# Starting the first projection from a transposed, unnormalised input

**Profiler page.** The page is one execution under the profiler, slowest core; times in us unless marked ns, Lnnn a source line. Parts: engine busy times, 40 slices in busy tenths (PEclk is TensorE's granted clock), DMA queues, the critical chain, the costliest instruction groups (busy, mean ns, idle before and its releaser), DMA issues.

```text
span 1213.0 us, 27990 instructions
## 1 busy us (share of the span) xinstructions
PE 891.5 (73%) x12510; PEld 638.6 (53%) x12510; DVE 338.6 (28%) x867; ACT 186.4 (15%) x470; POOL 28.6 (2%) x34
## 2 busy tenths in 40 slices
PE   6999998787665757575757989677757666666665
PEld 5666764664544535454545565655545444444453
DVE  1376454232121212121214562421202121111111
ACT  3323432010000000000003352111001000000000
POOL 2121000000000000000000000000000000000000
PEclk9999998999888888888889999799979798988788
DMA  9846135899999999999999742899999999999995
GB/s 398 331 165 243 70 139 208 340 407 425 429 428 430 427 429 430 427 429 427 430 427 429 297 175 79 317 411 428 427 429 427 428 428 428 430 426 430 428 430 250
DMA packets 31148, 440.79 MB, mean 363 GB/s; under 512 B 3584, under 2 KB 3712, under 8 KB 4480
## 3 DMA queue, kind: packets, MB, share of 16 engines
q1 hardware_dynamic: 30528, 438.32, 86.3%
q10 hardware_dynamic: 576, 1.83, 0.4%
HBM read 439.09 MB, written 1.05 MB: 363 GB/s over the span
## 4 chain that ended last, share of the span: by engine, by line
DMA 54%; PE 35%; DVE 5%; ACT 3%; issue 2%; SPq 1%; DVEq 0%; ACTq 0%
DMA side<-weights 45%; PE PS L456 11%; DMA ring<-weights 8%; PE PS L797 7%; PE PS L787 5%; PE PS L464 2%; PE PS L767 2%; DVE side L1194 1%; PE PS L807 1%; PE PS L491 1%; PE PS L526 1%; SPq L289 1%; ACT side L1013 1%; DVE scr L1194 1%; DVE st L1408 1%
## 5 line engine op out<-in xcount | busy, mean ns | idle before, releaser
L787 PE MATMUL PS<-ring,probT 128*32 128x128 f32 x5120 | 172.5, 294 | 78.4 <-DMA ring<-weights 70.7
L787 PEld LDWEIGHTS PS<-ring,probT 128*32 128x32 f32 x5120 | 153.0, 119 | 96.8 <-DMA ring<-weights 82.7
L787 PE MATMUL PS<-side,probT 128*32 128x128 f32 x3072 | 125.3, 330 | 87.6 <-DMA side<-weights 82.4
L787 PEld LDWEIGHTS PS<-side,probT 128*32 128x32 f32 x3072 | 108.3, 134 | 111.6 <-DMA side<-weights 102.0
L456 PE MATMUL PS<-ring,side 128*128 128x512 f32 (+1 forms) x352 | 148.2, 574 | 2.4 <-ACT side L920 1.4
L1194 DVE TENSOR_TENSOR scr<-scr,PS 128x128 f32<-128x128 f32 x64 | 18.4, 288 | 411.4 <-ACT scr L1121 411.4
L1624 DVE COPY probT<-PS 32x256 f32<-32x256 f32 x128 | 54.3, 424 | 189.8 <-PE PS L797 188.9
L456 PEld LDWEIGHTS PS<-ring,side 128*128 128x128 f32 x352 | 65.3, 190 | 70.1 <-issue 69.3
L797 PE MATMUL PS<-side,scr 128*32 128x256 f32 x1024 | 78.6, 457 | 32.0 <-DMA side<-weights 26.8
L797 PE MATMUL PS<-ring,scr 128*32 128x256 f32 x1024 | 71.4, 425 | 24.1 <-DMA ring<-weights 14.2
L1125 ACT ACTIVATE probT<-PS 32x256 f32<-32x256 f32 x128 | 47.8, 374 | 256.6 <-PE PS L797 255.8
(11 more groups left out here) (215 smaller groups left out, 680.7 us busy)
## 6 DMA issues: line engine op xcount, KB each, us to landing
ring<-weights SPq DMA_DIRECT2D x128, 2048.0 KB, 34.5
side<-weights SPq DMA_DIRECT2D x80, 2048.0 KB, 27.2
x<-x_in SPq DMA_DIRECT2D x2, 512.0 KB, 4.1
out<-x SPq DMA_DIRECT2D x2, 512.0 KB, 2.7
TB<-table ACTq DMA_DIRECT2D x1, 973.5 KB, 11.3
SM<-small ACTq DMA_DIRECT2D x1, 732.0 KB, 17.6
TB<-table ACTq DMA_DIRECT2D x1, 64.0 KB, 3.8
SM<-small ACTq DMA_DIRECT2D x1, 20.0 KB, 4.7
```

What stands on the lines that cost most here:

```text
L787: mm = pe.matmul(PS[f * CAP:(f + 1) * CAP, b, up * P:(up + 1) * P], gatherT[:, k, tok], w[:, k, f * P:(f + 1) * P], start=(k == 0), stop=( ...
```

**Timings so far.**

| | us |
|---|---|
| median of 3 runs | 1215.11 (1213.69 to 1215.48) |
| the profiled execution | 1214.79 |
| its span in the profile | 1213.0 |
| PE (TensorE) busy | 891.5 (73%) |
| DVE (VectorE) busy | 338.6 (28%) |
| ACT (ScalarE) busy | 186.4 (15%) |
| share of the last-ending chain: DMA, PE, DVE, ACT | 54%, 35%, 5%, 3% |
| landing of the small table's first 20 KB after its issue | 4.7 |

**Task.**

```python
def rmsnorm(x, gain):
    xf = x.astype(F32)
    y = xf * lax.rsqrt(jnp.mean(xf * xf, axis=-1, keepdims=True) + EPS)
    return (y * gain.astype(F32)).astype(x.dtype)

def even_mixer(h, w_in, lb, ...):          # h = rmsnorm(x, ev_norm)
    proj = h @ w_in
    a_q, a_f, a_i, a_g, b_q, b_kc, b_vc, ... = jnp.split(proj, cuts, axis=-1)
    a_out = hgrn2_mix(a_q, a_f, a_i, a_g, lb, hg_gain)
    ...

def hgrn2_mix(q, f_logit, inp, gate, lb, out_gain):
    z = f_logit.astype(F32)
    log_f = jnp.log(lb + (1.0 - lb) * jax.nn.sigmoid(z))
    k = (1.0 - lb) * jax.nn.sigmoid(-z)
    ...
```

**Modification.** The host passes a second copy of x, transposed (`xT_in`, 1 MB), which is loaded in two halves. VectorE and ScalarE multiply it by the gain alone (`xg`). Chunk 0 is laid out so that each of its four heads is one contiguous piece of 512 KB, loaded and waited for by itself, and TensorE multiplies each piece by `xg`. Meanwhile the tokens' reciprocal roots (`rs`) are worked out from x, put on diagonals (`rs_diag`) and multiplied by a matrix of ones on TensorE, between the third and the fourth head, which spreads them along the free axis of all partitions (`rsT`). VectorE multiplies `xg` by `rsT` to give `hT` for the other chunks, and multiplies chunk 0's result by `rsT` into `probT`, from which ScalarE reads its sigmoids. The 16 turns of x on TensorE are gone, and the loads of the large tables move from the ScalarE queue to the SyncE queue, behind chunk 1.

```diff
--- before.py
+++ after.py
@@ -80,12 +80,12 @@
     ("rw0", KD * NR), ("rw1", KD * NR), ("w2", 2 * 2 * HD)])
 SMALL_FIRST = SMALL["lb"][1]
 TABLE, TABLE_N = columns([
-    ("id", P), ("tri", P), ("ones", P), ("lvl", (LEVELS - 2) * P), ("causal", 2 * P), ("window", 2 * P),
+    ("id", P), ("ones", P), ("tri", P), ("lvl", (LEVELS - 2) * P), ("causal", 2 * P), ("window", 2 * P),
     ("cadd", TT * 16), ("cmul", TT * 16), ("cos", TT * 8), ("sin", TT * 8), ("ccos", 8), ("csin", 8),
     ("iota", CAP), ("rev", N_EXP), ("bd", 4), ("sum", 64), ("fold", 32), ("thr", MAXP - 1)])
-def build(nc, weights, small, table, x_in, out):
+def build(nc, weights, small, table, x_in, xT_in, out):
     F, I32 = mybir.dt.float32, mybir.dt.int32
     ALU, ACT, AX = mybir.AluOpType, mybir.ActivationFunctionType, mybir.AxisListType
     ctx = ExitStack()
@@ -146,6 +146,9 @@
         cat = xn
+        xT = xn[:, :, :].rearrange("p a n -> p (a n)").rearrange("p (k t) -> p k t", k=KD)
+        xg = side[1][:, 0:2048].rearrange("p (k t) -> p k t", k=KD)
+        rsT, rs_diag = scr[:, 0:S], scr[:, S:2 * S].rearrange("p (a t) -> p a t", a=TT)
         kdup = scr[:, 0:TT * 4 * 2 * HD].rearrange("p (a k r d) -> p a k r d", a=TT, k=4, r=2)
         lsum = probT[:, 0, :].rearrange("p (h t) -> p h t", h=HG_H)
         lrest = probT[:, 1, :].rearrange("p (h t) -> p h t", h=HG_H)
@@ -204,7 +207,12 @@
         x_loaded, tables_loaded = [sem(f"x_loaded{t}") for t in range(TT)], sem("tables_loaded")
         ident_loaded, small_loaded = sem("ident_loaded"), sem("small_loaded")
+        xT_loaded = [sem(f"xT_loaded{half}") for half in range(2)]
+        gained_dve, gained_act = sem("gained_dve"), sem("gained_act")
+        rs_spread, rs_turned, rsT_ready = sem("rs_spread"), sem("rs_turned"), sem("rsT_ready")
+        z_first, z_ready = sem("z_first"), sem("z_ready")
         w_landed = [sem(f"w_landed{i}") for i in range(NSLOT)]
+        first_landed = [sem(f"first_landed{h}") for h in range(HG_H - 1)] + [w_landed[0]]
         chunk_done = sem("chunk_done")
         zeroed = sem("zeroed")
         dve_step, act_step, pool_step = sem("dve_step"), sem("act_step"), sem("pool_step")
@@ -281,8 +289,23 @@
         @block.sync
         def _(sp):
+            def first_piece(h):
+
+                a, b = h * CW // HG_H, (h + 1) * CW // HG_H
+                sp.dma_start(ring[:, 0, a:b], weights[0, :, a:b]).then_inc(first_landed[h], 16)
+
+            def xT_half(half):
+                sp.dma_start(xT[:, 4 * half:4 * half + 4, :], xT_in[:, 4 * half:4 * half + 4, :]
+                             ).then_inc(xT_loaded[half], 16)
+
+            xT_half(0)
+            first_piece(0)
+            xT_half(1)
+            first_piece(1)
             for t in range(TT):
                 sp.dma_start(x[:, t, :], x_in[t * P:(t + 1) * P, :]).then_inc(x_loaded[t], 16)
+            first_piece(2)
+            first_piece(3)
             def load(slot, source):
@@ -321,7 +344,10 @@
                 last_of(end)
                 return end
-            for c in range(EV_CHUNKS):
+            for c in range(1, EV_CHUNKS):
+                if c == 2:
+                    sp.dma_start(TB[:, 2 * P:TABLE_N], table[:, 2 * P:TABLE_N]).then_inc(tables_loaded, 16)
+                    sp.dma_start(SM[:, SMALL_FIRST:SMALL_N], small[:, SMALL_FIRST:SMALL_N]).then_inc(tables_loaded, 16)
                 if c >= NRING:
                     sp.wait_ge(chunk_done, c - NRING + 1)
                 load(even_slot(c), weights[c])
@@ -399,7 +425,7 @@
                                    sm("hgg").unsqueeze(1).broadcast_to([P, HG_H, HG_D]),
                                    ALU.mult).then_inc(hgate_gained, 1)
-            pool.wait_ge(hT_turned, 2 * TT * 2 + 1)
+            pool.wait_ge(hT_turned, 2 * TT + 1)
             pool.memset(kT_lo[64:P, :, :], 0.0).then_inc(zeroed, 1)
             pool.wait_ge(zeroed, 12)
             pool.memset(kT_hi[0:64, :, :], 0.0).then_inc(zeroed, 1)
@@ -432,18 +458,13 @@
             def turn_tokens(u, t, half, iters=None):
-                if u == 0:
-                    if t == 0:
-                        pe.wait_ge(ident_loaded, 16)
-                    pe.wait_ge(xn_ready, t + 1)
-                elif u == 2:
+                if u == 2:
                     pe.wait_ge(m_acc[t], iters * 2)
                 else:
                     pe.wait_ge(x_ready, 2 * TT * (u // 2) + 2 * t + half + 1)
-                source = x if u else xn
                 for k in range(4 * half, 4 * half + 4):
                     tr = pe.transpose(PS[:, 2 * t + half, (k % 4) * P:(k % 4 + 1) * P],
-                                      source[:, t, k * P:(k + 1) * P], ident)
+                                      x[:, t, k * P:(k + 1) * P], ident)
                 tr.then_inc(hT_turned, 1)
             def hT_complete(u, t, half):
@@ -461,6 +482,8 @@
                 for h in range(HG_H):
                     for k in range(KD):
+                        if h == 0 and k % 4 == 0:
+                            hT_complete(0, 1, k // 4)
                         mm = pe.matmul(PS[:, bank0 + h // 2, (h % 2) * S:(h % 2 + 1) * S],
                                        w[:, k, h * P:(h + 1) * P], hT[:, k, :],
                                        start=(k == 0), stop=(k == KD - 1))
@@ -573,14 +596,29 @@
                 return project(w, groups[q][4], groups[q][0], n)
-            for t in range(TT):
-                for half in range(2):
-                    turn_tokens(0, t, half)
-            for t in range(TT):
-                for half in range(2):
-                    hT_complete(0, t, half)
-
-            project_T(cols(landed(0)), 4).then_inc(chunk_done, 1)
+            def project_first():
+
+                w = ring[:, 0, :].rearrange("p (h k n) -> p h k n", h=HG_H, k=KD)
+                for h in range(HG_H):
+                    pe.wait_ge(first_landed[h], 16)
+                    for k in range(KD):
+                        if h == 0 and k % 4 == 0:
+                            pe.wait_ge(gained_dve, k // 4 + 1)
+                            pe.wait_ge(gained_act, k // 4 + 1)
+                        mm = pe.matmul(PS[:, 4 + h // 2, (h % 2) * S:(h % 2 + 1) * S], w[:, h, k, :], xg[:, k, :],
+                                       start=(k == 0), stop=(k == KD - 1))
+                    if h == 1:
+                        mm.then_inc(z_first, 1)
+                    if h == 2:
+                        pe.wait_ge(ident_loaded, 16)
+                        pe.wait_ge(rs_spread, TT)
+                        for t in range(TT):
+                            tr = pe.matmul(PS[:, 0, t * P:(t + 1) * P], tb("ones"), rs_diag[:, t, :],
+                                           start=True, stop=True)
+                        tr.then_inc(rs_turned, 1)
+                mm.then_inc(chunk_done, 1)
+
+            project_first()
             project_T(cols(landed(1)), 6).then_inc(chunk_done, 1)
             w = cols(landed(2))
@@ -911,33 +949,39 @@
             def evacuate_hT(u, t):
-                if u == 0 and t == 0:
-                    act.wait_ge(small_loaded, 16)
                 half = 1 - u % 2
-                act.wait_ge(hT_turned, 2 * TT * u + 2 * t + half + 1)
+                act.wait_ge(hT_turned, 2 * TT * (u - 1) + 2 * t + half + 1)
                 g = sm("g%d" % u)
                 for k in range(4 * half, 4 * half + 4):
                     ins = act.activation(hT[:, k, t * P:(t + 1) * P], PS[:, 2 * t + half, (k % 4) * P:(k % 4 + 1) * P],
                                          ACT.Copy, scale=g[:, k:k + 1])
                 ins.then_inc(hT_halves[half], 1)
-            act.dma_start(TB[:, 0:P], table[:, 0:P]).then_inc(ident_loaded, 16)
+            def gain_half(half):
+
+                act.wait_ge(xT_loaded[half], 16)
+                for k in range(4 * half + 2, 4 * half + 4):
+                    ins = act.activation(xg[:, k, :], xT[:, k, :], ACT.Copy, scale=sm("g0")[:, k:k + 1])
+                ins.then_inc(gained_act, 1)
+
             act.dma_start(SM[:, 0:SMALL_FIRST], small[:, 0:SMALL_FIRST]).then_inc(small_loaded, 16)
             act.preload_act_table_set(LN_EXP)
-            norm(0, 0)
-            act.dma_start(TB[:, P:TABLE_N], table[:, P:TABLE_N]).then_inc(tables_loaded, 16)
-            act.dma_start(SM[:, SMALL_FIRST:SMALL_N], small[:, SMALL_FIRST:SMALL_N]).then_inc(tables_loaded, 16)
-            norm(0, 1)
+            act.wait_ge(small_loaded, 16)
+            gain_half(0)
+            act.dma_start(TB[:, 0:2 * P], table[:, 0:2 * P]).then_inc(ident_loaded, 16)
+            gain_half(1)
             act.wait_ge(lb_sub, 1)
             act.activation(s("lbe"), s("lbe"), ACT.Exp).then_inc(lb_exp, 1)
-            for t in range(TT):
-                evacuate_hT(0, t)
+            norm(0, 0)
+            norm(0, 1)
+            act.wait_ge(rs_turned, 1)
+            act.activation(rsT, PS[:, 0, 0:S], ACT.Copy).then_inc(rsT_ready, 1)
```

(41 more changed lines are left out.)

**Effect.** About level: a run takes 0.45% less time than it did.

| | before | after |
|---|---|---|
| median of 20 runs, us | 1215.51 (1212.44 to 1217.77) | 1208.74 (1204.54 to 1214.47) |
| ratio to before | | 0.9955, 95% interval 0.9943 to 0.9967 |
| span of the profiled execution, us | 1213.0 | 1206.6 |
| first projection starts, us | 13.41 | 6.32 |
| chunk 1 done, us | 42.80 | 36.39 |

The account below looks back on a forecast made before the run. The first 43 us were taken as serial, the chain as mostly DMA only from 275.68, its transfers released by TensorE. 7.2 - 0.3 - 0.4 - 0.3 = 6.2 us earlier, less about 0.3, gave 1209.2 us, range 1206.8 to 1212.8.

Parts of the forecast that it names:

- The start of the first product: Program head: TensorE's first projection starts at 6.2 us, 7.2 us earlier, after the first chunk 0 piece and one scaling.
- The slow first microseconds of TensorE: Chunks 0 and 1: their 29.4 us stay, plus 0.3 us for a start without the turns before it.
- The product with ones: Within chunk 0, after the third head: four added records of 128 columns cost about 0.4 us.
- The wait of chunk 1 for the normalised input: Between chunks 0 and 1: hT is whole near 22.4 us, when chunk 0 ends; chunk 1 waits up to 0.3 us.
- From 36 us to the end: After chunk 1: the head start moves later transfers forward whole, less about 0.3 us lost on the way.
- the strongest rival: DMA-bound expert phases end when they did and early contention delays the start: about 1216 us; within 0.2% given 0.09.
- The rival's other half: Program head: contention in the first 20 us delays the start; with the other half, time about 1216 us.
- The extra 1 MB of input: Loads at the program's head: costs 2.4 us of transfer, but chunks still land ahead of use.

**Why the prediction was right, and where its terms were off.**

**The cause.** The kernel is faster because TensorE starts its first projection at 6.32 us instead of 13.41, and most of these 7.1 us are still there at the end: 6.4 us by the two traces, 5.5 (4.0 to 6.9) by the timed runs. It takes two things together: a first product that doesn't wait for the norms, and weights that arrive in pieces. With chunk 0 loaded whole instead of in four pieces, all else as changed, TensorE started at 12.12 and the ratio to the kernel before was 1.0001 (0.9988 to 1.0015). With pieces and transposed input, but the norms worked out ahead of the product, it started at 13.39 and the ratio was 1.0010 (0.9996 to 1.0024). Each half alone leaves the other as the last thing to arrive: the norms, or 3 MB of transfers (both halves of the transposed input and the whole chunk). With the large tables' loads moved and nothing else, the start stayed at 13.41 and the ratio was 1.0011 (0.9994 to 1.0027).

**The start of the first product.** The prediction put it at 6.2, 7.2 us earlier; it was 6.32, 7.09 earlier. The parts of that estimate were less good than its sum. It had the first piece of chunk 0 landing at about 5.5 and a scaling of the input to follow; the piece landed at 6.22, 0.7 us later, and the scaling, which ended at 6.18, was covered by it. That the two errors cancel is luck. The load was the last to arrive, but by 0.04 us only, and the scaling itself had waited until 5.27 for the small table of gains, for which the prediction had no term; a faster load alone would have gained next to nothing. What was late is the first transfer. The prediction took the 4.3 us at which the first 512 KB had landed before; the first half of the transposed input landed at 5.05, and the piece 1.17 us after it, as the 1.2 counted for it. Up to 4.34 us the transfers moved 138 GB/s here and 190 in the kernel before; why they began more slowly is open. Stretches of the trace (bounds, length, busy us of the five engines with their instructions, granted clock, DMA share, GB/s), the changed kernel first:

```profile
0.00:6.00 6.00, 0.00 (x0) 0.00 (x0) 0.69 (x1) 2.01 (x3) 5.00 (x13) 1.00 0.62 209
6.00:12.00 6.00, 5.68 (x18) 4.76 (x19) 0.93 (x3) 2.29 (x6) 1.52 (x3) 1.00 1.00 387
```

and with chunk 0 in one load:

```profile
0.00:6.00 6.00, 0.00 (x0) 0.00 (x0) 0.69 (x1) 1.98 (x3) 5.00 (x13) 1.00 0.64 227
6.00:12.00 6.00, 0.00 (x0) 0.00 (x0) 0.93 (x3) 1.33 (x4) 1.53 (x3) 1.00 0.94 379
```

The bytes moved in the first 12 us are nearly the same (209 and 387 GB/s against 227 and 379), and TensorE starts 5.80 us earlier with the pieces. The split doesn't bring more bytes, it brings the needed 512 KB first. The Trainium skill says in "Perfetto Trace Analysis", section "DMA Optimizations", that splitting transfers may let some of them start sooner and, where the DMA engines are generally idle, the whole task end sooner. Here their busy share was 0.62 up to 6 us and 1.00 in the next six, and the split still paid 5.80 us of start. In "DMA: Bandwidth & Descriptors", section "Why a DMA increments its semaphore by 16 and not by 1", the Trainium skill says that only the full count tells that all data has landed. The kernel with the whole chunk waits for the full count of its one load, and so for all 2 MB; what a smaller count would have given, no run here shows.

**The slow first microseconds of TensorE.** The kernel before took 29.4 us for chunks 0 and 1 and ran slowly at their start. The prediction kept that time and added 0.3 for a start without the turns of x ahead of it. In the two traces the 64 records of chunk 0 took 15.58 us before (29.39 less 13.81) and 15.82 after, 0.24 more. The size was right, but it is smaller than what changes by itself: in two more kernels with the same head they took 16.38 and 16.40 us, and the kernel before with only its tables moved took 14.06 (27.87 less 13.81). See the last section.

**The product with ones, which spreads the tokens' factors over all partitions.** Predicted 0.4 us, measured 0.44 (18.68 to 19.12).

**The wait of chunk 1 for the normalised input.** Predicted up to 0.3 us, and the sum took the 0.3. There was none: the input was whole at 22.01 and chunk 0 ended at 22.58. This term was wrong. The prediction had the input ready at 22.4, when chunk 0 was to end, and took the most that chunk 1 might wait; the input came 0.57 us ahead of its use, and the norms were on their diagonals at 15.28, 3.4 us before the product with ones began.

**From 36 us to the end.** Predicted a loss of 0.3 on the way. TensorE is 6.41 us ahead at chunk 2 and 6.37 at the last combination of the last expert step, so the two traces show next to none; the timed runs, with 5.5 us (4.0 to 6.9), allow none and allow 2.4. The size of this term is not settled. With the tables' loads moved and nothing else, TensorE was 1.52 us ahead at chunk 2, 2.01 at the first gather and 0.19 at the first projection of layer 1, and that kernel was no faster (1.0011): a lead of that size can't be told from what one trace gains or loses in the expert phase. The mechanism, that TensorE's head start moves the loads which it releases, held against the strongest rival, that DMA-bound expert phases would end when they did. With the product of chunk 1 done twice, 13.8 us more work at 36 us, the time rose by 12.9 us by the ratios and 15.0 by the spans, and TensorE's idle time stayed at 310.7 us. With 896 more matmul records put inside the expert phases, TensorE was busy 14.0 us more, the time was that of the changed kernel (0.9958, 0.9941 to 0.9975, against 0.9955), and TensorE's idle time fell from 310.6 to 297.8 us. About the same amount of work costs its whole length ahead of the expert phases and next to nothing inside them. So "bound by DMA" holds for those stretches and not for the program: in the stretch from 276 to 660 us DMA moves 428 GB/s before and after alike, and what counts is when such a stretch begins. Before, and then after (columns as above):

```profile
276.00:660.00 384.00, 251.76 (x4462) 179.00 (x4452) 73.64 (x176) 36.35 (x105) 2.01 (x3) 0.88 1.01 428
```

```profile
276.00:660.00 384.00, 255.72 (x4340) 179.87 (x4332) 77.38 (x200) 37.79 (x110) 2.01 (x3) 0.86 1.01 428
```

**The sum.** 7.09 - 0.24 - 0.44 = 6.41 us by the traces, where the prediction had 6.2 less 0.3. The timed runs gave 1208.74 us against 1209.2 predicted, and by the ratio a gain of 5.5 us against 5.9. The rival's other half, that contention in the first 20 us delays the start, showed little: the piece landed 0.7 us later than counted on, from a cause that is open, and the start came only 0.12 us later because the scaling didn't have to follow the piece. The extra 1 MB of input delayed no later chunk, as TensorE had no gap from 6.32 to 108 us.

**What to carry to other kernels.**

Look at which stage a saving lies in, and not at the share of the whole chain. In this program the chain is mostly DMA, but the loads of the transfer-bound stages are released by the work ahead of them, and that work counted in full, while work added inside those stages cost next to nothing. At a program's start, list what the first product needs in the order of its landing, and cut off both the largest load and the longest arithmetic that need not be there: here a factor per token, which can be applied to the result, and three quarters of the weights. Here cutting off one of the two gained nothing.

**What the runs showed of the hardware.**

The first matmul records of the program run at about half their later rate, for a time that differs from trace to trace. With the changed kernel's head TensorE started at 6.32, 6.25 and 6.13 us in three kernels; between 10 and 11 us it ran 7 records in the first and 4 in the other two. Stretches of 1.5 us (bounds, length, PE busy and records, granted clock, DMA share, GB/s), kernel before:

```profile
13.40:14.90 1.50, 1.49 (x4) 1.00 1.09 464
14.90:16.40 1.50, 1.50 (x5) 1.00 1.03 438
16.40:17.90 1.50, 1.50 (x8) 1.00 1.02 431
17.90:19.40 1.50, 1.50 (x9) 1.00 0.88 375
```

and the same with the tables' loads moved:

```profile
13.40:14.90 1.50, 1.49 (x7) 1.00 0.89 382
14.90:16.40 1.50, 1.50 (x9) 1.00 0.96 401
```

With the norms worked out first, where TensorE began this product at 13.39:

```profile
17.90:19.40 1.50, 1.50 (x5) 1.00 0.89 372
```

Four or five records against nine. In the first two kernels TensorE started its turns at 8.3 and its product at 13.41, and the fast rate came three microseconds apart, which is the 1.5 us between 29.39 and 27.87; one trace of each can't say whether the moved tables had a part in it. With the norms first, the slow rate lasted to 19.4 us, 6 us after the start. The transfers don't set the rate: they moved 438 GB/s beside five records and 431 beside eight. The granted clock reads 1.00 throughout, so the profile doesn't label this, and that it is the clock is inferred from the rate and not shown. The Trainium skill describes such a start in "TensorE: Matmul & The Clock Gate", section "What's actually happening": from idle the array gets 1.2 GHz and, once it has been busy for a while, 2.4 GHz, at a moment that isn't tied to the kernel's start. The halved rate and the differing moment agree with it, the granted clock of 1.00 does not. The 64 records of chunk 0 took from 14.06 to 17.08 us in the seven traces, so a change of less than about 1.5 us at the program's head can't be judged from two of them.
